# Unscaled grouped queries, their root mean square as the scale of the exponential, and an earlier rotation

## The chip, the core and the metric

The kernel runs on one core of one Trainium2 chip. The core has a matrix engine (TensorE, PE in the rows), a vector engine (VectorE, DVE), a scalar engine (ScalarE, ACT), GpSimd (POOL) and a queue that issues DMA transfers (SyncE, SP). Each engine works through its own program in order, and waits on semaphores that the others raise. The metric is the device time of one execution in microseconds (us), and lower is better.

## What is computed

The reference is a stack of two transformer blocks on 256 tokens of width 1024, in float32. The second block has two layers. In each, a mixer with four branches (Fourier, convolution, grouped-query attention, differential attention) runs over the tokens x and, except in the last layer, over a context of 256 tokens. The change lies in the grouped-query branch and in what stands around it:

```python
def rms_norm_2(x, g):
    x32 = x.astype(jnp.float32)
    y = x32 * lax.rsqrt(jnp.mean(x32 * x32, axis=-1, keepdims=True) + EPS)
    return (y * g.astype(jnp.float32)).astype(x.dtype)
...
def gqa_q(zq, g, cos, sin):
    b, l, _ = zq.shape
    q = rms_norm_2(zq.reshape(b, l, GQA_Q_HEADS, HEAD_DIM), g).transpose(0, 2, 1, 3)
    if cos is not None:
        q = rope(q, cos, sin)
...
def gqa_attend(q, k, v):
    s = jnp.einsum("bhgqd,bhkd->bhgqk", q, k).astype(jnp.float32) * (HEAD_DIM ** -0.5)
    p = jax.nn.softmax(s, axis=-1).astype(v.dtype)
    return jnp.einsum("bhgqk,bhkd->bhgqd", p, v)
...
    y_four = fourier_mix(zf) @ lp["w_four"]
...
    y_gqa = gqa_merge(o_gqa) @ lp["w_gqa"]
    y_diff = diff_merge(o_diff, lp["diff_norm"], lam_init) @ lp["w_diff"]
...
    ys = jnp.stack([y_four, y_conv, y_gqa, y_diff], axis=2)
    return jnp.sum(gates * ys, axis=2) @ lp["w_out"]
```

There are 8 query heads and 2 key heads of 64 columns, 256 tokens, and a convolution of 31 taps over 512 channels. The normalisation divides each query by the root of its mean square over the head, which is one number per token and head.

## The kernel before

The second block runs as four passes (`PASSES`): c0 and x0 in layer 0, c1 and x1 in layer 1, c over the context and x over the tokens. c1 computes keys and values only. x0 and x1 rotate queries and keys (rope); they have a number `rx`, and are called rope passes here. c0, x0 and x1 are full passes with a number `nf`.

**Units.** All large products run in units of 1 MB of weights, 256 output columns each: `conv_u`, `conv_g`, `four`, `q`, `dq`, `dk`, `dv` have two units in a full pass, `kv` one, `gate0` four, `proj0` two, and so on (`schedule()`). A unit's weights are landed by SP, copied by ScalarE into a high half (`split_high`, L426), and VectorE subtracts to get the rest half (`split_rest`, L432); TensorE then makes three products for each chunk (`product`, L849), 48 matmuls in a unit. `split_rest` of a unit needs that the unit two before it is done, since there are two buffers for rest halves.

**Order of the work.** Each engine's program is written out by hand. On VectorE, `linear(name, beside=...)` goes over the units of a product: for each it first makes the w_rest of the next unit, then what `until`, the unit's own output and `beside` name for it. So what stands in `beside` of a unit runs next to that unit's matmuls. On TensorE, `before={...}` names small products that run ahead of a unit.

**Before diff attention, on TensorE (L1384 to L1442).** conv_u, conv_g, four, q, then `fourier_heads` (L1327), kv, `fourier_tokens` (L1336), dq with `turn_v` (L1343) ahead of its second unit, dk with `square_sums` (L1352) ahead of its second, dv. In a rope pass `swap_dq` and `swap_dk` (L1358) stand ahead of gate0[0] and gate0[1], and `swap_qk`, which multiplies queries and key by the half-swapping matrix, ahead of proj0. Banks of the PSUM tile M hold the results of these small products.

**Beside them, on VectorE (L2573 to L2592).** 30 tap rounds of the convolution (`taps`, L2496), one round being four products of 128x256. `mean_squares` (L2468) takes the square sums of queries and key out of PSUM, ScalarE takes the roots (`roots`), and `normed(c)` (L2473, L2475) makes a reciprocal and a product for each of the five chunks: four of queries, one of the key. `rotate_d` (L2528 to L2530) rotates dq and dk, `rotate_q` and `rotated_q` (L2518 to L2522) rotate queries and key beside proj0, and the last two tap rounds follow them.

**Attention.** `attention` runs first for `diff` and then for `gqa`, 16 tasks each. ScalarE and GpSimd split keys, queries and values into high and rest halves (L1556, L827); TensorE makes scores (L1012, or L849 in gqa); VectorE takes the negated maximum (`negative_max`, L2081); ScalarE the exponential with that as bias and a row sum (L1562); VectorE normalises (L2089, L2091 or L2097); TensorE turns the probabilities (L1023), ScalarE and VectorE split them (L1569, L2102). Quarters of gate and proj units fill TensorE's time between. `conv_sums` (L1413) of the first diff task needs all taps. ScalarE enters diff attention behind `d_rot`:

```python
                linear(p + "proj0", None)
                act.wait_ge(v_ready, num + 1)
                if rx is not None:
                    act.wait_ge(d_rot, 3 * rx + 3)
```

## Time and profile before

| what | value |
|---|---|
| median of three runs | 2358.92 us (2355.76 to 2359.42) |
| the profiled execution, its own time | 2358.22 us |
| its span, first to last instruction | 2356.4 us |
| mean granted clock of TensorE | 0.971 of full speed |
| busy share of TensorE, VectorE, ScalarE, GpSimd | 93%, 69%, 43%, 9% |
| chain that ended last, by engine | PE 76%, DVE 14%, ACT 4%, issue 3%, DMA 2%, POOL 1% |

A matmul's record is longer than the distance to the next, since matmuls are pipelined; the pieces of the chain show the pace. The window of c0 from 650 to 787 us holds 137 us with TensorE busy in 130.84 of them; that of x0 from 1190 to 1328 us holds 138 and 123.73; that of x1 from 1794 to 1931 us holds 137 and 123.25. These windows end where the diff attention of the pass begins.

### The profile page before, as it was taken

To read this page: it belongs to the slowest core of one execution; us is meant where nothing else is said; L and a number is where in the kernel's file an instruction comes from. 1 tells how busy PE (TensorE), PEld (TensorE's weight loads), DVE (VectorE), ACT (ScalarE), POOL (GpSimd) and SP (SyncE) were. 2 spreads that over 40 slices of the span, in tenths; PEclk is the share of its full clock that TensorE was granted. 3 is DMA by queue.
4 is the path that set the end of the run, shared out by engine and by line. 5 is a ranking of instruction groups with operands and counts; after the bars stand their busy time and mean duration, and the time that the engine had idled before them with its cause. 6 is when DMAs were issued, how large, how long until landed. Compare 5 with 4: busy or idle time off the path is not lost.

```text
span 2356.4 us, 41646 instructions
## 1 busy us (share of the span) xinstructions
PE 2192.0 (93%) x17181; PEld 2048.3 (87%) x17181; DVE 1618.6 (69%) x2081; ACT 1005.8 (43%) x1189; POOL 206.9 (9%) x201
## 2 busy tenths in 40 slices
PE   8898998999999889999999779999999977999998
PEld 6675996899999878999999668999999976889998
DVE  8887564655588776655578968665467896866554
ACT  4113445543444554433444355444344435544432
POOL 3762003000000110000000110000000011100000
PEclk9999999999999999999999899999999988999999
DMA  7678774565554433455555222455545532234651
GB/s 247 237 282 311 246 271 154 166 197 194 176 168 155 126 108 126 162 186 188 188 175 165 90 72 91 158 164 187 198 152 176 154 108 72 90 126 145 194 196 72
DMA packets 290483, 393.09 MB, mean 167 GB/s; under 512 B 8518, under 2 KB 256668, under 8 KB 283676
## 3 DMA queue, kind: packets, MB, share of 16 engines
q1 hardware_dynamic: 285620, 383.53, 49.6%
q10 hardware_dynamic: 3624, 6.31, 0.8%
q8 instruction: 112, 1.84, 0.3%
q0 software_dynamic: 1088, 1.10, 0.2%
q14 instruction: 39, 0.32, 0.0%
HBM read 387.66 MB, written 3.15 MB: 166 GB/s over the span
## 4 chain that ended last, share of the span: by engine, by line
PE 76%; DVE 14%; ACT 4%; issue 3%; DMA 2%; POOL 1%; DVEq 0%; SPq 0%; ACTq 0%
PE L L849 60%; PE M L849 3%; DVE w_rest L432 3%; PE L L1100 2%; PE M L983 2%; PE L L1086 2%; ACT w_high L426 1%; PE M L1336 1%; DVE work L2601 1%; PE L L1113 1%; DVE work L2473 1%; DMA raw<-in_w_ada 1%; DVE m L1967 1%; PE L L1169 1%; DVE n_rest L1976 1%
## 5 line engine op out<-in xcount | busy, mean ns | idle before, releaser
L849 PE MATMUL L<-n_high,w_high 128*128 128x256 f32 x3360 | 955.8, 284 | 19.9 <-DVE w_rest L432 7.1
L849 PE MATMUL L<-n_rest,w_high 128*128 128x256 f32 x3360 | 939.8, 280 | 0.0
L849 PE MATMUL L<-n_high,w_rest 128*128 128x256 f32 x3360 | 939.7, 280 | 0.0
L432 DVE TENSOR_TENSOR w_rest<-raw,w_high 128x2048 fp32r<-128x2048 f32 x293 | 671.2, 2292 | 231.6 <-PE L L849 225.1
L426 ACT ACTIVATE w_high<-raw 128x2048 fp32r<-128x2048 f32 x293 | 561.1, 1915 | 380.1 <-PE L L849 341.6
L849 PEld LDWEIGHTS L<-n_high,w_high 128*128 128x128 f32 x3360 | 639.9, 190 | 40.9 <-issue 30.7
L849 PEld LDWEIGHTS L<-n_rest,w_high 128*128 128x128 f32 x3360 | 638.4, 190 | 0.6
L849 PEld LDWEIGHTS L<-n_high,w_rest 128*128 128x128 f32 x3360 | 638.0, 190 | 0.0
L849 PE MATMUL L<-hid_high,w_high 128*128 128x256 f32 x768 | 214.8, 280 | 3.1 <-DVEq L2396 3.1
L849 PE MATMUL L<-hid_high,w_rest 128*128 128x256 f32 x768 | 213.8, 278 | 0.0
L849 PE MATMUL L<-hid_rest,w_high 128*128 128x256 f32 x704 | 196.0, 278 | 0.0
L2496 DVE SCALAR_TENSOR_TENSOR work<-work,tapc 128x256 f32<-128x256 f32 x360 | 153.9, 497 | 4.4 <-DVE work L2475 1.7
L849 PEld LDWEIGHTS L<-hid_high,w_high 128*128 128x128 f32 x768 | 144.5, 188 | 4.6 <-issue 4.5
L849 PEld LDWEIGHTS L<-hid_high,w_rest 128*128 128x128 f32 x768 | 144.3, 188 | 0.0
L849 PE MATMUL L<-b_high,w_high 128*128 128x256 f32 x432 | 127.7, 296 | 14.9 <-DVE gate L2031 8.6
L849 PEld LDWEIGHTS L<-hid_rest,w_high 128*128 128x128 f32 x704 | 133.3, 189 | 0.1
L2393 DVE TENSOR_TENSOR gate<-gate,L 128x512 f32<-128x512 f32 x44 | 30.3, 688 | 145.1 <-PE L L849 145.1
L849 PE MATMUL L<-b_rest,w_high 128*128 128x256 f32 x432 | 124.2, 288 | 0.0
L849 PE MATMUL L<-b_high,w_rest 128*128 128x256 f32 x432 | 123.8, 287 | 0.0
L1562 ACT ACTIVATE work<-M,soft 128x512 f32<-128x512 f32 (+1 forms) x104 | 62.6, 602 | 137.4 <-DVE soft L2081 137.3
L827 POOL TENSOR_TENSOR hc_r<-kv,hc_r 128x512 fp32r<-128x512 f32 (+1 forms) x16 | 21.2, 1331 | 1023.3 <-ACT hc_r L1556 1023.3
L849 PEld LDWEIGHTS L<-b_high,w_high 128*128 128x128 f32 x432 | 85.8, 199 | 20.7 <-issue 20.0
(396 smaller groups left out, 2800.4 us busy)
## 6 DMA issues: line engine op xcount, KB each, us to landing
raw<-in_w_in SPq DMA_DIRECT2D x116, 1024.0 KB, 5.5
raw<-in_w_ffn SPq DMA_DIRECT2D x99, 1024.0 KB, 5.3
raw<-in_w_ada SPq DMA_DIRECT2D x32, 1024.0 KB, 6.4
raw<-in_w_out SPq DMA_DIRECT2D x16, 1024.0 KB, 5.3
raw<-in_w_gate SPq DMA_DIRECT2D x11, 1024.0 KB, 5.3
raw<-in_w_up SPq DMA_DIRECT2D x11, 1024.0 KB, 5.4
raw<-in_w_down SPq DMA_DIRECT2D x11, 1024.0 KB, 5.0
work<-in_w_ada SPq DMA_DIRECT2D x8, 1024.0 KB, 7.4
```

What stands on the lines that cost most here:

```text
L426: nc.scalar.activation(w_high[:, u.first % 4, :], raw[:, u.first % 4, :], ACT.Copy).then_inc(high_ready, 1)
L432: nc.vector.tensor_tensor(w_rest[:, u.first % 2, :], raw[:, u.first % 4, :], w_high[:, u.first % 4, :].bitcast(F32), ALU.subtract).then_in ...
L849: ins = mm(dst, a, b, start=first and i == 0, stop=last and i == 2, skip_group_check=skip)
L983: ins = mm(M[:, 0, 0:T], ones[:, :], m[:, c, :], start=c == 0, stop=c == DC - 1)
L1086: ins = mm(bank[:, o * T:(o + 1) * T], w[:, c, o * P:(o + 1) * P], acts[:, c, :], start=c == 0, stop=c == DC - 1)
L1100: ins = mm(bank[:, a * T:(a + 1) * T], acts[:, c, a * P:(a + 1) * P], w[:, c, :], start=c == 0, stop=c == DC - 1)
L1113: ins = mm(L[32 * q:32 * q + 2, 2, :], silu_c[:, kc, :], raw[:, early_slot(i), q * 512:(q + 1) * 512], start=kc == 0, stop=kc == 7, skip_g ...
L1169: ins = mm(L[32 * r:32 * r + 32, 3, 0:T], CT[:, i, 4 * d + c, 32 * r:32 * r + 32], z[:, r, :], start=k == 0, stop=k == 3, skip_group_check ...
L1336: ins = mm(M[:, c // 2, c % 2 * T:(c % 2 + 1) * T], y1[:, c, a, k * P:(k + 1) * P], dft256[:, k, a, :], start=i == 0, stop=i == 3)
L1562: A(exps[i % 3][:, 0:nk], score_bank[x["g"] % 2][:, 0:nk], ACT.Exp, bias=soft[:, x["g"] % 4, 0:1], accum_out=soft[:, x["g"] % 4, 2:3]).the ...
L2393: V.tensor_tensor(hh, sg, L[:, k2, :], ALU.mult).then_inc(dve_step, 1)
L2496: V.scalar_tensor_tensor(acc[:, c, :], conv_in[:, c, bass.ds(k, T)], tapc[:, l, bass.ds(4 * k + c, 1)], acc[:, c, :], ALU.mult, ALU.add).t ...
```

## The change

Queries are no longer normalised before the scores. ScalarE's output of the q units writes the query times its gain (`lam[:, l, 7:8]`) to `qk`, and its square to `dq`, which is free then. New products `q_sums` on TensorE sum the squares over each head with the tokens on the partitions: 16 columns for two halves of tokens and eight heads. ScalarE takes the root (`q_roots`), VectorE the reciprocal (`q_scales`), and `q_scale` holds one factor for each token and head. In gqa attention the exponential reads it as its scale, and the negated maximum is multiplied by it first. The key is normalised as before, alone. In a rope pass the queries are swapped right behind `fourier_tokens` (`swap_q`) and rotated on VectorE beside dq0; the key is swapped ahead of gate0[2] (`swap_k`) and rotated beside gate0[3]. `turn_v` and `square_sums` move ahead of dk0. Tap rounds move to earlier units; in c0 the last is beside gate0[3], in a rope pass the last two stay behind proj0's second merge. `d_rot` counts four events in a rope pass instead of three.

```diff
+        q_scale = sb("q_scale", [P, 2, 8])
...
+                def q_sums():
+
+                    evacuated(pe, p + "q")
+                    pe.wait_ge(four1c, 4 * (nf + 1))
+                    for qt in range(2):
+                        for c in range(HC):
+                            ins = mm(M[:, 3, 8 * qt + 2 * c:8 * qt + 2 * c + 2], dq[:, c, qt * P:(qt + 1) * P], pair_ones[:, 0:P:HEAD],
+                                     start=True, stop=True)
+                    ins.then_inc(qn_sum, 1)
+
                 def turn_v():
                     evacuated(pe, p + "kv")
+                    if full:
+                        pe.wait_ge(qn_root, nf + 1)
+                    if rx is not None:
+                        pe.wait_ge(d_rot, 4 * rx + 1)
                     for a in range(2):
                         ins = nc.tensor.transpose(M[:, 3, a * P:(a + 1) * P], oT[:, 0, a * P:(a + 1) * P], ident[:, :])
                     ins.then_inc(k_ready, 1)
 
                 def square_sums():
 
-                    if full:
-                        pe.wait_ge(branch_ready, 2 + 4 * nf + 1)
+                    if rx is not None:
+                        pe.wait_ge(d_rot, 4 * rx + 1)
                     pe.wait_ge(qk_sq, num + 1)
-                    for c in (range(HC + 1) if full else (HC,)):
-                        ins = mm(M[:, c // 2, c % 2 * T:(c % 2 + 1) * T], pair_ones[:, :], t2[:, c, :], start=True, stop=True)
-                    ins.then_inc(qk_sum, 1)
+                    mm(M[:, 2, 0:T], pair_ones[:, :], t2[:, HC, :], start=True, stop=True).then_inc(qk_sum, 1)
...
+                def swap_q():
+                    pe.wait_ge(qn_root, nf + 1)
+                    swap_halves(qk, HC, 2)
+
                 def swap_dq():
                     evacuated(pe, p + "dq")
-                    pe.wait_ge(qk_ms, num + 1)
+                    pe.wait_ge(branch_ready, 2 + 4 * nf + 1)
                     swap_halves(dq, HC, 0)
 
                 def swap_dk():
                     evacuated(pe, p + "dk")
+                    pe.wait_ge(qk_ms, num + 1)
                     pe.wait_ge(v_ready, num + 1)
                     swap_halves(t1, HC, 2)
 
-                def swap_qk():
+                def swap_k():
                     pe.wait_ge(qk_n, num + 1)
-                    pe.wait_ge(d_rot, 3 * rx + 2)
-                    swap_halves(qk, HC + 1, 0)
+                    pe.wait_ge(d_rot, 4 * rx + 2)
+                    swap_halves(qk[:, HC:HC + 1, :], 1, 0)
...
                     cols_linear(p + "q")
                     fourier_heads()
                     cols_linear(p + "kv")
+                    q_sums()
                     fourier_tokens()
-                    cols_linear(p + "dq", before={1: turn_v})
-                    cols_linear(p + "dk", before={1: square_sums})
+                    if rx is not None:
+                        swap_q()
+                    cols_linear(p + "dq")
+                    cols_linear(p + "dk", before={0: lambda: (turn_v(), square_sums())})
                     rows_linear(p + "dv")
...
                 if rx is not None:
-                    cols_linear(p + "gate0", before={0: swap_dq, 1: swap_dk})
-                    whole_units(p + "proj0", 0, before={0: swap_qk})
-                    pe.wait_ge(d_rot, 3 * rx + 3)
+                    cols_linear(p + "gate0", before={0: swap_dq, 1: swap_dk, 2: swap_k})
+                    whole_units(p + "proj0", 0)
+                    pe.wait_ge(d_rot, 4 * rx + 4)
...
-                    A(exps[i % 3][:, 0:nk], score_bank[x["g"] % 2][:, 0:nk], ACT.Exp, bias=soft[:, x["g"] % 4, 0:1],
-                      accum_out=soft[:, x["g"] % 4, 2:3]).then_inc(expd, 1)
+                    if kind_of(key) == "gqa":
+                        at, scale = 1, q_scale[:, x["qt"], x["h"]:x["h"] + 1]
+                    else:
+                        at, scale = 0, 1.0
+                    A(exps[i % 3][:, 0:nk], score_bank[x["g"] % 2][:, 0:nk], ACT.Exp, bias=soft[:, x["g"] % 4, at:at + 1],
+                      scale=scale, accum_out=soft[:, x["g"] % 4, 2:3]).then_inc(expd, 1)
...
+                def q_out(j, k, u):
+
+                    A(dq[:, 2 * j:2 * j + 2, :], L[:, k % 4, :].rearrange("p (a t) -> p a t", a=2), ACT.Square)
+                    return A(qk[:, 2 * j:2 * j + 2, :], L[:, k % 4, :].rearrange("p (a t) -> p a t", a=2), ACT.Copy, scale=lam[:, l, 7:8])
+
+                def q_roots():
+                    act.wait_ge(qn_sum, nf + 1)
+                    A(q_scale[:, :, :].rearrange("p a h -> p (a h)"), M[:, 3, 0:16], ACT.Sqrt, scale=1.0 / HEAD, bias=flat[:, 2:3]).then_inc(qn_root, 1)
...
-                    out_to(p + "q", qk)
+                    linear(p + "q", q_out)
...
-                linear(p + "kv", kv_out, {} if full else {0: lambda: squares_of(10, hx)})
+                linear(p + "kv", kv_out, {0: q_roots if full else lambda: squares_of(10, hx)})
...
-                           beside={0: fourier_out, 1: squares})
-                beside = {1: roots} if full else {0: lambda: root_of(10), 1: squares}
+                           beside={0: lambda: (squares(), fourier_out())})
+                beside = {0: roots} if full else {0: lambda: root_of(10), 1: squares}
...
-                    V.tensor_reduce(soft[:, x["g"] % 4, 0:1], score_bank[x["g"] % 2][:, 0:nk], AX.X, ALU.max,
-                                    negate=True).then_inc(neg_max, 1)
+                    top = V.tensor_reduce(soft[:, x["g"] % 4, 0:1], score_bank[x["g"] % 2][:, 0:nk], AX.X, ALU.max, negate=True)
+                    if kind_of(key) == "gqa":
+                        link(top)
+                        V.tensor_tensor(soft[:, x["g"] % 4, 1:2], soft[:, x["g"] % 4, 0:1], q_scale[:, x["qt"], x["h"]:x["h"] + 1],
+                                        ALU.mult).then_inc(neg_max, 1)
+                    else:
+                        top.then_inc(neg_max, 1)
...
+                def q_scales():
+                    dve.wait_ge(qn_root, nf + 1)
+                    link(V.reciprocal(q_scale[:, :, :], q_scale[:, :, :]))
...
                 def rotate_q():
-                    dve.wait_ge(qk_rot, 3 * rx + 3)
-                    for b, c0, w in banks:
-                        link(V.tensor_tensor(t2[:, c0:c0 + w, :], M[:, b, 0:w * T].rearrange("p (a t) -> p a t", a=w), bc(1, w), ALU.mult))
-                    link(V.tensor_tensor(qk, qk, bc(0, 5), ALU.mult))
-
-                def rotated_q():
-                    V.tensor_tensor(qk, qk, t2, ALU.add).then_inc(d_rot, 1)
+                    dve.wait_ge(consts_in, 16 * 5)
+                    dve.wait_ge(qk_rot, 4 * rx + 1)
+                    link(V.tensor_tensor(t2[:, 0:HC, :], M[:, 2:4, :].rearrange("p b (c t) -> p (b c) t", c=2), bc(1, HC), ALU.mult))
+                    link(V.tensor_tensor(qk[:, 0:HC, :], qk[:, 0:HC, :], bc(0, HC), ALU.mult))
+                    V.tensor_tensor(qk[:, 0:HC, :], qk[:, 0:HC, :], t2[:, 0:HC, :], ALU.add).then_inc(d_rot, 1)
+
+                def rotate_k():
+                    dve.wait_ge(qk_rot, 4 * rx + 4)
+                    link(V.tensor_tensor(t2[:, HC, :], M[:, 0, 0:T], rope[:, 1, :], ALU.mult))
+                    link(V.tensor_tensor(qk[:, HC, :], qk[:, HC, :], rope[:, 0, :], ALU.mult))
+                    V.tensor_tensor(qk[:, HC, :], qk[:, HC, :], t2[:, HC, :], ALU.add).then_inc(d_rot, 1)
...
-                linear(p + "dq", beside={0: lambda: taps(12, 2), 1: lambda: (v_out(), taps(14, 2))})
-                linear(p + "dk", beside={0: lambda: (fourier_split(), taps(16, 1)), 1: lambda: (mean_squares(), taps(17, 2))})
-                linear(p + "dv", beside={0: lambda: (normed(HC), taps(19, 1)), 1: lambda: (normed(0), taps(20, 1))})
+                linear(p + "dq", beside={0: lambda: (taps(12, 4), q_scales(), rotate_q() if rx is not None else None), 1: lambda: taps(16, 2)})
+                linear(p + "dk", beside={0: lambda: (v_out(), mean_squares(), fourier_split(), taps(18, 1)), 1: lambda: taps(19, 2)})
+                linear(p + "dv", beside={0: lambda: (k_normed(), taps(21, 1)), 1: lambda: taps(22, 2)})
...
                 if rx is not None:
-                    linear(p + "gate0", beside={0: lambda: (rotate_d(0, dq, dq), taps(21, 1)), 1: lambda: (normed(1), taps(22, 1)),
-                                                2: lambda: (rotate_d(1, t1[:, 0:HC, :], kdT[:, :, 0:T]), taps(23, 1)),
-                                                3: lambda: (normed(2), last_norm(), taps(24, 1))})
-                    linear(p + "proj0", four_merged, {0: rotate_q, 1: lambda: (rotated_q(), taps(29, 2))}, until={0: lambda: taps(25, 4)})
+                    linear(p + "gate0", beside={0: lambda: rotate_d(0, dq, dq), 1: lambda: taps(24, 2),
+                                                2: lambda: rotate_d(1, t1[:, 0:HC, :], kdT[:, :, 0:T]),
+                                                3: lambda: (rotate_k(), taps(26, 1))})
+                    linear(p + "proj0", four_merged, {1: lambda: taps(29, 2)}, until={0: lambda: taps(27, 2)})
                 else:
-                    linear(p + "gate0", beside={0: lambda: (normed(1), taps(21, 2)), 1: lambda: (normed(2), taps(23, 2)),
-                                                2: lambda: (last_norm(), taps(25, 2)), 3: lambda: taps(27, 2)})
-                    linear(p + "proj0", four_merged, until={0: lambda: taps(29, 2)})
+                    linear(p + "gate0", beside={0: lambda: taps(24, 2), 1: lambda: taps(26, 2), 2: lambda: taps(28, 2),
+                                                3: lambda: taps(30, 1)})
+                    linear(p + "proj0", four_merged)
```

On TensorE in x0, behind the kv unit; `M<-work` is the Fourier product over tokens. Before, and then now:

```order
L849 MATMUL L<-n_high,w_rest 128x256
L1336 MATMUL M<-work 128x256 x16
L849 MATMUL L<-n_high,w_high 128x256
L849 MATMUL L<-n_rest,w_high 128x256
L849 MATMUL L<-n_high,w_rest 128x256
```

```order
L852 MATMUL L<-n_high,w_rest 128x256
L1349 MATMUL M<-pair_ones,work 128x2 x8
L1339 MATMUL M<-work 128x256 x16
L1373 MATMUL M<-work,swap 128x256 x4
L852 MATMUL L<-n_high,w_high 128x256
```

The query sums (128x2, `q_sums`) stand ahead of the Fourier products now, and the swap of four query chunks behind them, ahead of dq0.

On VectorE in x0, from the last tap round ahead of proj0's first merge on (`m<-gate,L` is a merge of two banks, `work<-M,rope` and `work<-work,rope` are the rotation). Before, and then now:

```order
L2492 REGISTER_ALU
L2492 COMPARE_AND_BRANCH
L2031 SCALAR_TENSOR_TENSOR m<-gate,L 128x512 x2
L2518 TENSOR_TENSOR work<-M,rope 128x512 x2
L2518 TENSOR_TENSOR work<-M,rope 128x256
L2519 TENSOR_TENSOR work<-work,rope 128x1280
L432 TENSOR_TENSOR w_rest<-raw,w_high 128x2048
L2031 SCALAR_TENSOR_TENSOR m<-gate,L 128x512 x2
L2522 TENSOR_TENSOR work<-work 128x1280
```

```order
L2527 REGISTER_ALU
L2527 COMPARE_AND_BRANCH
L2066 SCALAR_TENSOR_TENSOR m<-gate,L 128x512 x2
L434 TENSOR_TENSOR w_rest<-raw,w_high 128x2048
L2066 SCALAR_TENSOR_TENSOR m<-gate,L 128x512 x2
L2527 UNCONDITIONAL_BRANCH
L2527 ISA
```

The rotation of queries and key is gone from between and behind the two merges, and two tap rounds (from the branch on) follow the second merge directly.

On VectorE in the gqa attention of x0, between the two normalisations of diff heads (`work<-work,lam`). Before, and then now:

```order
L2602 SCALAR_TENSOR_TENSOR work<-work,lam 128x512
L2089 RECIPROCAL soft<-soft 128x1
L2091 TENSOR_SCALAR work<-work,soft 128x512
L2617 COPY work<-M 64x256
L2102 TENSOR_TENSOR work_r<-M,work_r 128x4x128
L2081 TENSOR_REDUCE soft<-M 128x1
L2601 RECIPROCAL work<-work 128x512
L2602 SCALAR_TENSOR_TENSOR work<-work,lam 128x512
```

```order
L2636 SCALAR_TENSOR_TENSOR work<-work,lam 128x512
L2129 RECIPROCAL soft<-soft 128x1
L2131 TENSOR_SCALAR work<-work,soft 128x512
L2651 COPY work<-M 64x256
L2142 TENSOR_TENSOR work_r<-M,work_r 128x4x128
L2116 TENSOR_REDUCE soft<-M 128x1
L2119 TENSOR_TENSOR soft<-soft,q_scale 128x1
L2635 RECIPROCAL work<-work 128x512
L2636 SCALAR_TENSOR_TENSOR work<-work,lam 128x512
```

Each reduction is followed by a product of one column with `q_scale` now, ahead of whatever came next.

## Rows read from the trace of the kernel before

**Rows 1.** Chain of waits in order of time, pass c0: start us, us, what.
```profile
773.07 7.35 PE L L849 x48
```
**Rows 2.** Waits, 700 to 790 us (pass c0): us in total, times, longest.
```profile
PE L L849 <- DVE w_rest L432: 2.6, 2, 1.9
PE L L849 <- issue: 2.4, 1, 2.4
...
PE M L1012 <- POOL work_r L827: 1.3, 1, 1.3
```
**Rows 3.** Windows, TensorE alone: stretch, its us, busy (instructions), granted clock, DMA.
```profile
756.88:764.20 7.32, 7.32 (x48) 0.77 0.46 143
```
**Rows 4.** Chain of waits in order of time, pass x0, TensorE.
```profile
1229.42 6.91 PE M L1336 x32
1236.33 5.66 PE L L849 x48
1241.99 0.22 PE M L1343 x2
...
1253.52 2.16 PE M L1352 x10
...
1302.71 4.04 PE M L1358 x10
```
**Rows 5.** Timeline of TensorE, pass x0: start us, us, engine, line, [idle before <-releaser].
```profile
1302.71 1.91 PE L1358 MATMUL M<-work,swap 128*128 128x256 f32 x5 [4.20 <-DVEq L2501]
...
1328.16 0.79 PE L1012 MATMUL M<-hc_r,qd_r 64*128 64x512 f32 x2 [10.04 <-POOL work_r L827]
```
**Rows 6.** Pass x1: a piece of the chain, and waits, 1885 to 1936 us.
```profile
1905.77 4.63 PE M L1358 x10
...
PE M L1012 <- POOL work_r L827: 9.9, 1, 9.9
...
PE M L1358 <- DVEq L2501: 4.2, 1, 4.2
```
**Rows 7.** Timeline of VectorE, pass x0.
```profile
1219.67 3.25 DVE L2496 SCALAR_TENSOR_TENSOR work<-work,tapc 128x256 f32<-128x256 f32 x8
...
1284.40 1.74 DVE L2473 RECIPROCAL work<-work 128x256 f32<-128x256 f32 x1
...
1288.38 2.28 DVE L432 TENSOR_TENSOR w_rest<-raw,w_high 128x2048 fp32r<-128x2048 f32 x1
1290.59 1.22 DVE L2528 TENSOR_TENSOR work<-M,rope 128x1024 f32<-128x1024 f32 x1
...
1323.35 6.78 DVE L2496 SCALAR_TENSOR_TENSOR work<-work,tapc 128x256 f32<-128x256 f32 x8
```
**Rows 8.** Timelines where diff attention starts: GpSimd in x0 and c0, VectorE in c0.
```profile
1324.22 2.93 POOL L827 TENSOR_TENSOR hc_r<-kv,hc_r 128x512 fp32r<-128x512 f32 x2 [424.14 <-ACT hc_r L1556]
1327.11 0.90 POOL L827 TENSOR_TENSOR work_r<-work,qd_r 128x256 fp32r<-128x256 f32 x1
...
782.81 3.48 POOL L827 TENSOR_TENSOR hx_r<-kv,hx_r 128x256 fp32r<-128x256 f32 x2 [353.49 <-ACT hx_r L1556]
...
783.17 2.52 DVE L432 TENSOR_TENSOR w_rest<-raw,w_high 128x2048 fp32r<-128x2048 f32 x1 [0.23 <-DVE m L2031]
```
**Rows 9.** Chain of waits, gqa attention of x0: first and last of its reductions.
```profile
1408.36 0.70 DVE soft L2081
...
1465.62 0.68 DVE soft L2081
```
**Rows 10.** Timelines of VectorE and ScalarE: the nearest rows to the added work.
```profile
1334.93 0.21 DVE L2096 TENSOR_SCALAR soft<-soft,lam 128x1 f32<-128x1 f32 x1
...
1203.55 0.60 ACT L1487 ACTIVATE work<-L 128x512 f32<-128x512 f32 x1 [3.03 <-PE L L849]
...
1261.98 1.28 ACT L1851 ACT_TABLE_LOAD   x1
...
1330.99 0.69 ACT L1562 ACTIVATE work<-M,soft 128x512 f32<-128x512 f32 x1 [5.51 <-DVE soft L2081]
```

38 lines of the change are left out of this document (14 added, 24 removed).

## Prediction

> **What bounds the kernel now.** I read the page's busy shares first (TensorE is busy 93% of the span, in the table above), then the chain of waits in order of time, then TensorE's idle time with what ended it. Nearly all of the span is TensorE at its own pace: a unit of 48 matmuls takes 5.66 us [rows 4]. What an edit outside TensorE can give is its idle time, and the slowed matmuls behind it. The reader should see three such places in the stretch that the change touches.
>
> In c0 TensorE waits twice for the rest half of the weights on VectorE, 2.6 us in total, and once more for 2.4 us put down to issue [rows 2]. I take that third one for the same wait: it stands before the first unit of proj0, whose w_rest VectorE makes last. [...] The last wait of that group, 1.3 us on GpSimd [rows 2], is another matter: it is the start of diff attention, which needs GpSimd's split of the first key.
>
> In x0 the rotation products of L1358 wait 4.20 us for VectorE's last normalisation, and run 4.04 us where ten such instructions at full clock took 2.16 (L1352) [rows 4, 5]. Then diff attention starts 10.04 us late, released by GpSimd [rows 5]. GpSimd had been waiting for ScalarE's splits, and those for `rotated_q`: the rotation's last add stands behind the second proj0 merge on VectorE. x1 repeats it: 4.2 us, a piece of 4.63 us, 9.9 us [rows 6].
>
> Why VectorE is late can be added up for the eight units dk0 to gate0[3] of a rope pass, in prices of [rows 7]: eight w_rest at 2.2 (2.28 with its overlap) are 17.6; nine rounds of four taps at 0.40 (3.25 for eight) are 14.3; five normalisations, each a reciprocal of 1.74 and a product of a tap's form, 11.0; the two rotations of dq and dk 7.4 (three operations of some 1.22 each); the mean squares of 1280 columns 1.5 and the Fourier split 1.2, estimated from the rotation's 1.22 for 1024. That is 53.0 us. TensorE needs 8 x 5.66 + 2.16 + two swaps of four products (8/10 of 2.16 each) = 50.9. VectorE is the bound there, and what is left over, the query rotation, lands on the start of attention. In c0 the same units hold 13 tap rounds and no rotations: 51.9 against 47.5.
>
> **The change, part by part.** *VectorE.* Four of five normalisations and most of the mean squares go; the query's rotation moves to the dq0 step; tap rounds move ahead. The same eight units now hold, in a rope pass, 17.6 + 14.3 + 2.2 (key) + 7.4 + 1.3 (the key's small rotation) + 0.4 + 0.4 + 1.2 = 44.8 us, against 49.8 for TensorE. In c0 it is 42.4 against 45.9. No single step is over 6.2 us, and a w_rest can be 3.4 us late (a unit less 2.28) before TensorE waits. The step that swells is dq0: w_rest, four rounds, the 16-column reciprocal and the rotation, 2.2 + 6.4 + 0.2 + 3.7 = 12.5. Its cover is TensorE's stretch from the end of kv to the end of dq0: query sums, Fourier products 6.91, swap 1.7, unit 5.66, some 16 us [rows 4]. So I let the waits on w_rest and `last_norm` go entirely, with the slow matmuls behind them: c0 2.6 + 2.4 + 1.7 + 1.7 = **8.4**; x0 4.20 + 1.88 = **6.1**; x1 4.2 + 2.47 = **6.7**.
>
> *Start of attention.* With the queries rotated early, ScalarE no longer waits; its splits come right behind its last w_high copy. Let U be the end of the first proj0 unit; the second ends at T = U + 5.7. ScalarE copies w_high (some 1.9) and has the first key half at U + 2.6. GpSimd then needs 2.93 + 0.90 [rows 8], so undisturbed the first score could run at U + 6.6 = T + 0.9. But VectorE's w_rest stands at U + 1.6 to U + 3.8 there, behind two merges. In c0, where it stands at this place already, GpSimd's two key splits of half the width took 3.48, more than the 2.93 of x0's wide ones, and the w_rest itself began 0.23 late [rows 8]. That row is the nearest, so I let the splits wait until U + 3.8: the score at T + 2.1. The wait left is 2.1 instead of 10.04 (9.9): **7.9** in x0, **7.8** in x1. The low end of that wait is 0.9; the high end 3.5, if a second split is held up like c0's. What follows a 2.1 us gap I take at the slow clock, as now, so nothing is gained there.
>
> [...]
>
> *Added on TensorE.* Eight query-sum products with two moving columns, as fp32 two instructions each: 16. Their price is not in the trace: at most the 0.216 of a 256-column instruction (2.16 for ten); below nothing it cannot be, since they are more instructions. Each loads new weights, as the transposes of L1343 do at 0.11 [rows 4], the nearest row, so I take 1.8 us, and eight of ten square-sum instructions go, 1.7. **0.1** more per pass, 1.7 at the high end. *Root.* ScalarE's table load of 1.28 [rows 10] moves to the kv step; sums, load and root are done some 3.4 us behind kv, the swap needs them after 8.7: hidden by the Fourier products. ScalarE's second copy per q unit (0.60) lies in waits of 3.03 us [rows 10].
>
> *Added in gqa attention.* Each of 16 tasks per pass gets a 128x1 product behind its reduction, with a wait between: 0.21 from [rows 10] and 0.04 for the wait, and VectorE's whole queue stands behind it: the next normalisation, the rest halves of the turned probabilities that TensorE waits for, the merges. Four of the 16 reductions are on the chain (first and last in [rows 9]; c0 and x1 have four as well), so 4 x 0.25 = **1.0** per pass. The ends are 0 and 16 x (0.25 + 0.09) = 5.4, where 0.09 is an exponential against a plain copy [rows 10], for the scale that it now reads.
>
> [...]
>
> *Sum.* 8.4 + 6.1 + 6.7 + 7.9 + 7.8 - 3 x 0.1 - 3 x 1.0 = 33.6. The profiled execution took 2358.2 (a span of 2356.4 and 1.8 around it), 0.7 below the median of 2358.92. 2358.2 - 33.6 = **2325** us.
>
> **The rivals.** *gqa pays in full* (14%): 5.4 per pass, 13.2 more, **2338**. For: the queue is strictly in order. Against: only four reductions are on the chain now. *Taps late at attention* (12%): the last eight taps now stand behind the second merge, at T + 1.6. Eight took 3.25, or 6.78 beside GpSimd's splits [rows 7]. At 6.78 the first reduction comes at T + 8.4, 6.3 us after the score instead of 2.1, so 4.2 per rope pass, **2333**. *More comes free* (9%): splits undisturbed and gqa hidden, 2.4 + 3, **2319**. *Slower* (3%): taps at 6.78 / 8 = 0.85 in the whole stretch dq0 to gate0[3]; 15 rounds of four are 27 us more, slack takes 8.9 (5.0 in the eight units, 3.9 in dq), so 18 per pass, and 54 - 34 = 20 over before: **2378**. It decides from 0.74 us a tap. Against it: GpSimd was idle for 424 us before x0's splits [rows 8], and taps there take 0.40. *It doesn't do what it says* (2%): the sums or the root hold the swap until VectorE is as late as now, **2358**.
>
> **How the numbers follow.** The forecast has 60%, its own range 2318 to 2331. With the rivals, 95% lies faster by over 0.2% (4.7 us, about what a measurement of this kernel can tell from no change), 2% within, 3% slower. The range 2314 to 2341 takes in three rivals and the unknown prices (query sums at 0.216: 4.8).
>
> **What would show it.** Right: no wait of L849 on w_rest between kv and proj0 in c0, x0 and x1; rotation products without a 4 us wait; the first L1012 of the rope passes 1 to 3 us behind proj0 and some 14 us earlier after kv; about four of the new products on the chain per gqa. Wrong: the swap waiting on ScalarE's root, the convolution sums waiting on taps, taps well over 0.40 us, or a gqa stretch longer by 3 us or more.

## The result, and the profile of the changed kernel

The changed kernel takes 2344.36 us in the median of four runs (2342.42 to 2346.19); the kernel before takes 2359.17 in four. The ratio is 0.9939, with a 95% interval of 0.9914 to 0.9963. It is faster, as forecast, but by 14.8 us where 33.6 were forecast, and it lies above the range of 2314 to 2341. The profiled execution took 2345.94 (a span of 2344.1).

The page of the changed kernel begins like this (busy us, share of the span, instructions):

```profile
span 2344.1 us, 41787 instructions
## 1 busy us (share of the span) xinstructions
PE 2201.4 (94%) x17205; PEld 2059.1 (88%) x17205; DVE 1589.0 (68%) x2104; ACT 1008.1 (43%) x1198; POOL 205.9 (9%) x202
```

The stretch that the prediction spoke of did what it said, and rather more. These are TensorE's waits in c0 (700 to 786 us), x0 (1225 to 1330) and x1 (1820 to 1925), which answer to [rows 2, 5, 6]:

```profile
PE M L1015 <- POOL work_r L830: 0.5, 1, 0.5
...
PE M L1015 <- POOL work_r L830: 1.6, 1, 1.6
PE M L1436 <- DVEq L2536: 1.0, 1, 1.0
...
PE M L1436 <- DVEq L2536: 1.7, 1, 1.7
PE M L1015 <- POOL work_r L830: 1.6, 1, 1.6
```

No wait on w_rest is left, and none on a normalisation. The waits of 10.04 and 9.9 us at the start of diff attention are 1.6 us. New is a wait of the convolution's sums (L1436, L1413 before) for the last taps, 1.0 and 1.7 us.

The chain of x0 (start us, us, what), answering to [rows 4]:

```profile
1226.68 5.65 PE L L852 x48
1232.33 1.68 PE M L1349 x16
1234.01 7.01 PE M L1339 x32
1241.03 1.73 PE M L1373 x8
1242.76 11.31 PE L L852 x96
1254.06 0.22 PE M L1360 x2
1254.28 0.43 PE M L1368 x2
1254.71 21.78 PE L L852 x192
1276.50 1.73 PE M L1373 x8
1278.22 5.46 PE L L852 x48
1283.68 1.73 PE M L1373 x8
1285.40 5.66 PE L L852 x48
1291.06 0.43 PE M L1373 x2
1291.49 22.84 PE L L852 x192
```

TensorE runs from the kv unit to the end of proj0 without a gap. The query sums (L1349) take 1.68 us, where 1.8 were estimated. From the end of kv to the first score it is 1232.33 to 1315.89, 83.6 us, where it was 1229.42 to 1328.16, 98.7 us [rows 4, 5]: 15.2 less. In x1 it is 15.0 less (98.6 to 83.6), and in c0 9.2 (86.2 to 77.1). That is 39.4 us, more than the 36.6 that the prediction has for these stretches. **So the missing gain was not lost up to the first scores.** Most of it went into stretches that the diff does not touch. The longest of them is the second half of x1's feed-forward, 11 units in one piece of the chain. It stands at the end of the execution, first before, then now:

```profile
2279.57 60.10 PE L L849 x528
```

```profile
2263.95 63.60 PE L L852 x528
```

The same 528 matmuls take 3.5 us more, without a wait in between. The windows of TensorE over these two stretches have the granted clock at 1.00 (stretch, its us, busy of PE and of PEld with instructions, granted clock, DMA share, GB/s). Before, and then now:

```profile
2282.00:2337.00 55.00, 55.00 (x487) 55.00 (x486) 1.00 0.33 116
```

```profile
2266.00:2324.00 58.00, 58.00 (x485) 58.00 (x485) 1.00 0.32 110
```

One matmul comes 113.8 ns behind the other before, and 120.5 ns now. The rows of single matmuls show it too (start us, us, what). Two rows that are ten apart, in this piece and in proj0 of x0, before:

```profile
2299.83 0.28 PE L849 MATMUL L<-hid_rest,w_high 128*128 128x256 f32 x1
...
2300.96 0.28 PE L849 MATMUL L<-hid_high,w_rest 128*128 128x256 f32 x1
```

```profile
1307.01 0.28 PE L849 MATMUL L<-b_high,w_high 128*128 128x256 f32 x1
...
1308.18 0.28 PE L849 MATMUL L<-b_rest,w_high 128*128 128x256 f32 x1
```

and now:

```profile
2299.78 0.28 PE L852 MATMUL L<-hid_rest,w_high 128*128 128x256 f32 x1
...
2300.98 0.28 PE L852 MATMUL L<-hid_high,w_rest 128*128 128x256 f32 x1
```

```profile
1302.76 0.28 PE L852 MATMUL L<-b_rest,w_high 128*128 128x256 f32 x1
...
1303.96 0.28 PE L852 MATMUL L<-b_high,w_rest 128*128 128x256 f32 x1
```

That is 113 and 117 ns a matmul before, 120 and 120 now. The table has all such rows in the traces of the two profiled executions: for each matmul of a weight tile (w_high or w_rest) with one of the tiles named, the time from the start of the matmul before it to its own start, where that is 108 to 124 ns, so that waits and slow clocks drop out. The averages in ns are:

| weight products with | before | changed | share at 119 ns or more, before and changed |
|---|---|---|---|
| n_high, n_rest (9,700) | 115.1 | 115.2 | 5%, 8% |
| hid_high, hid_rest (2,224) | 115.5 | 120.0 | 6%, 99% |
| b_high, b_rest (1,130 such pairs of 1,296 products) | 114.8 | 119.6 | 5%, 85% |

By these averages the two groups of tiles cost some 2,224 x 4.5 ns + 1,296 x 4.8 ns = 16 us, an estimate, since the 4.8 is the average of the 1,130 pairs. What n, hid and b are made of and how they are multiplied is not in the diff. What is in it is a line that the prediction passed over: `q_scale = sb("q_scale", [P, 2, 8])`, 64 bytes in each partition, declared between `soft` and `rstd`. In the two built programs the tiles stand in the order of their declaration: rstd, m, gate, hid, b and work stand 64 bytes further than before, and raw, w_high, w_rest and n stand where they stood. w_high begins at byte 49,280 of each partition and w_rest at 82,048, both 128 past a multiple of 256; n_high at 98,624, 64 past one; hid_high and b_high, which take turns at one place, began at 182,592, 64 past one, and now begin at 182,656, 128 past one.

### The profile page after: what moved, and what is told of

Read it like the earlier page. It is cut to its first block, busy times and chain, and to the rows that moved or that the text cites. A ratio compares the mean times of both kernels' runs of the same rounds, so it can differ in the third digit from the quotient of the medians.

```text
span 2344.1 us, 41787 instructions
## 1 busy us (share of the span) xinstructions
PE 2201.4 (94%) x17205; PEld 2059.1 (88%) x17205; DVE 1589.0 (68%) x2104; ACT 1008.1 (43%) x1198; POOL 205.9 (9%) x202
## 4 chain that ended last, share of the span: by engine, by line
PE 80%; DVE 11%; ACT 4%; issue 2%; DMA 2%; ACTq 0%; POOL 0%; DVEq 0%
PE L L852 64%; PE M L852 3%; PE L L1103 2%; DVE w_rest L434 2%; PE M L986 2%; PE L L1089 2%; ACT w_high L428 1%; PE M L1339 1%; DVE work L2635 1%; DVE m L2002 1%; PE L L1116 1%; DMA raw<-in_w_ada 1%; PE L L1172 1%; DVE n_rest L2011 1%; DVE soft L2116 1%
## 5 line engine op out<-in xcount | busy, mean ns | idle before, releaser
L2531 DVE SCALAR_TENSOR_TENSOR work<-work,tapc 128x256 f32<-128x256 f32 x360 | 146.9, 477 | 1.0 <-DVE m L2066 1.0
L2116 DVE TENSOR_REDUCE soft<-M 128x1 f32<-128x512 f32 (+1 forms) x104 | 58.3, 580 | 44.9 <-PE M L1015 24.6
```

The lines of the kernel that those rows point to most:

```text
L2116: top = V.tensor_reduce(soft[:, x["g"] % 4, 0:1], score_bank[x["g"] % 2][:, 0:nk], AX.X, ALU.max, negate=True)
L2531: V.scalar_tensor_tensor(acc[:, c, :], conv_in[:, c, bass.ds(k, T)], tapc[:, l, bass.ds(4 * k + c, 1)], acc[:, c, :], ALU.mult, ALU.add).t ...
```

## The experiments

All ratios are against the kernel before on the same chip, whose median lay between 2356.67 and 2362.98 there. The last columns are the average distances of matmuls in ns, as above, and where tiles begin within 256 bytes.

| run | ratio, 95% interval | n | hid | b | weights; n; hid and b begin at |
|---|---|---|---|---|---|
| changed kernel | 0.9939 (0.9914 to 0.9963) | 115.2 | 120.0 | 119.6 | 128; 64; 128 |
| e1_scale_in_gap | 0.9857 (0.9839 to 0.9876) | 115.5 | 116.0 | 115.6 | 128; 64; 64 |
| e2_before_64 | 1.0058 (1.0041 to 1.0075) | 115.3 | 120.0 | 119.7 | 128; 64; 128 |
| e3_after_256 | 0.9864 (0.9847 to 0.9880) | 115.8 | 116.0 | 116.3 | 128; 64; 64 |
| e4_after_128 | 0.9865 (0.9841 to 0.9888) | 114.5 | 115.6 | 117.7 | 128; 64; 192 |
| e5_all_64 | 0.9855 (0.9820 to 0.9891) | 115.0 | 116.5 | 115.0 | 192; 128; 128 |
| e6_all_at_0 | 1.0034 (1.0016 to 1.0053) | 118.7 | 119.0 | 118.7 | 128; 0; 0 |
| e7_four_more | 0.9926 (0.9902 to 0.9950) | 115.7 | 115.5 | 115.8 | as e1 |
| e8_taps_sooner | 0.9813 (0.9783 to 0.9844) | 115.5 | 115.5 | 115.6 | as e1 |
| e9_rotate_late | 0.9900 (0.9868 to 0.9933) | 115.1 | 115.4 | 115.3 | as e1 |
| e10_no_scale | 0.9823 (0.9788 to 0.9858) | 115.2 | 115.5 | 115.8 | as e1 |
| e11_at_96 | 1.0007 (0.9992 to 1.0023) | 118.3 | 118.3 | 118.3 | 128; 96; 96 |
| e12_at_32 | 1.0000 (0.9984 to 1.0016) | 118.0 | 118.3 | 117.9 | 128; 32; 32 |

### Is it the place of the tiles? (e1 to e4)

The kernel before already has two tiles that nothing uses, `ahead_of_n` (192 bytes) and `behind_n` (832), on either side of n. e1 puts q_scale into the second:

```diff
-        q_scale = sb("q_scale", [P, 2, 8])
+        q_scale = behind_n[:, 0:16].rearrange("p (a h) -> p a h", a=2)
```

> The changed kernel, with q_scale put into 64 of the 832 unused bytes of the tile behind_n, so that every other tile stands where it stood before the change. Theory A (place): what took back half of the expected gain is that q_scale, declared ahead of rstd, pushes hid_high, hid_rest, b_high, b_rest and work 64 bytes further, and that products with a weight tile and one of the four then run at a distance of 120 ns instead of 113 to 118 (2224 products with hid at 120.0 against 115.5 ns on average, 1296 with b at 119.7 against 114.8: 9.9 + 6.4 = 16 us). A expects those averages back at 115 to 116 and a time of 2328 us (2344.4 - 16; 2325 to 2332). Theory B (order): the distance of two products settles on one of these values by the order and timing of the program, wherever the tiles stand. B expects hid and b at 119 to 120 as in the changed kernel and 2344 us (2341 to 2347).

e2 is the counterpart: no instruction of the change, only its 64 bytes, in the kernel before.

```diff
         soft = sb("soft", [P, 4, 4])
+        idle = sb("idle", [P, 16])
```

> The kernel before, with an unused tile of 64 bytes a partition declared between soft and rstd; no instruction is added or moved. Theory A (place) expects products with hid_high, hid_rest, b_high and b_rest at 119 to 120 ns apart instead of 115, and 2375 us (2359 + 16; 2371 to 2378). Theory B (order) expects no change: 2359 us (2355 to 2362), with hid and b at 115.

The same piece of the chain in e1 and then in e2:

```profile
2256.63 60.10 PE L L852 x528
```

```profile
2292.91 63.60 PE L L850 x528
```

e1 took 2329.41 us (2325.60 to 2335.22) and e2 2375.22 (2373.63 to 2377.60), both as theory A said (e2 on a chip where the kernel before takes 2362.98, so 12 to 14 us more and not quite 16). The theory of order falls from both sides: with the change's order and the old places the piece takes 60.10, with the old order and the new places 63.60. The 64 bytes cost the changed kernel 15 to 19 us (by the medians and by the ratios of it and e1), and the kernel before 0.58% of 2359, 13.7 us. The 60.10 alone would not carry this, since a piece can take more at the old places too (62.44 in e5, last section); the averages of the table do.

e3 and e4 ask which places are slow, with an unused tile of 192 and of 64 bytes behind q_scale:

```diff
         q_scale = sb("q_scale", [P, 2, 8])
+        idle = sb("idle", [P, 48])    # e4: 16
```

> The changed kernel with an unused tile of 192 bytes behind q_scale, so that hid_high and b_high stand 256 bytes further than before the change instead of 64. Theory A (place) has two forms. A1: what counts is the place within 256 bytes, which is that of before again (64 past a multiple of 256; the changed kernel has 128, which is also that of the weight tiles): hid and b at 115, 2328 us. A2: any move from where they stood costs: 2344 us. Theory B (order): 2344 us, hid and b at 120.

> The changed kernel with an unused tile of 64 bytes behind q_scale, so that hid_high and b_high stand 128 bytes further than before the change, 192 past a multiple of 256. Theory A in the form that only the same place as the weight tiles (128 past a multiple of 256) is slow: hid and b below 118 on average and 2326 to 2334 us. Theory A in the form that every place other than that of before is slow, and theory B: hid and b at 119 to 120, 2344 us (2341 to 2348).

Both recover the gain. 256 bytes further is as good as the old place (0.9864 against e1's 0.9857, hid at 116.0 ns in both), so the place within 256 bytes counts here (A1). At 192 the moving tiles are as far behind the weights as they were ahead of them at 64, and hid is as fast there, 115.6 ns; b is at 117.7. That is no third value of the place: at 64 apart a product follows at one of two paces (last section), and 96% of e4's products with b kept the slower one.

### Places, or places against the weights? (e5, e6, e11, e12)

e5 moves everything by 64 bytes, weights included; e6 moves n, hid and b to multiples of 256 bytes. e11 and e12 do the like for 96 and 32 past one, in the kernel of e8 (below).

```diff
+        idle = sb("idle", [P, 16])                 # e5, ahead of raw
         raw = sb("raw", [P, RAW, UNIT])
...
-        ahead_of_n = sb("ahead_of_n", [P, 48])
+        ahead_of_n = sb("ahead_of_n", [P, 32])     # e6; e11: 56, e12: 40
...
-        behind_n = sb("behind_n", [P, 208])
+        behind_n = sb("behind_n", [P, 224])        # e6; e11: 200, e12: 216
...
         soft = sb("soft", [P, 4, 4])
+        idle = sb("idle", [P, 48])                 # e6; e11: 8, e12: 56
```

> The changed kernel with q_scale in the unused bytes as in e1, and an unused tile of 64 bytes ahead of the first weight tile, so that all large tiles stand 64 bytes further together: weights at 192 past a multiple of 256, n_high, hid_high and b_high at 128. Distances between tiles are those of e1, absolute places are not. Theory A3: what is slow is a moving tile and a weight tile at the same place within 256 bytes. It expects e1's time, 0.986 of before (0.984 to 0.988), and n, hid and b at 115 to 116 ns. Theory A4: 128 past a multiple of 256 is a slow place by itself. It expects n, hid and b all at 119 to 120: 9,900 products with n at 4.7 ns more and the 16 us of hid and b, 0.986 + 62/2359 = 1.012 of before.

> e1 with n_high, n_rest, hid and b moved to multiples of 256 bytes (weights stay at 128 past one, so the two are as far apart as they can be within 256). Theory A3 (only the same place is slow) expects e1's time, 0.986 of before (0.983 to 0.989), averages of 114 to 117 ns. A theory A5, in which the distance of two products falls the further the two places lie apart, expects nearly all products of n, hid and b at 113: some 14,000 products at 2 to 2.5 ns less, 28 to 35 us, 0.972 of before.

> e8 with n, hid and b at 96 past a multiple of 256 bytes, weights at 128: 32 bytes apart within 256. So far 0 apart gave 120 ns, 64 apart on either side 115 to 116, 128 apart 118.8. Theory P (the place within 128 bytes counts, and half of 128 apart is best) expects averages between 115.5 and 120 and 0.984 to 0.994 of before. Theory Q (only the same place within 128 is slow): 115 to 116 ns and e8's 0.981.

> e8 with n, hid and b at 32 past a multiple of 256 bytes, weights at 128: 96 apart within 256. Theory P (the place within 128 bytes counts, and half of 128 apart is best) expects what e11 gives, between 115.5 and 120 ns and 0.984 to 0.994 of before. Theory Q (only the same place within 128 is slow): 115 to 116 ns and e8's 0.981. If e11 and e12 differ, the distance counts within 256 and with its sign.

e5 settles the first question. n, hid and b stand at 128, where hid and b had 120.0 and 119.6 ns in the changed kernel; the weights stand at 192; the averages are 115.0 to 116.5 ns, and the time is e1's (0.9855 and 0.9857). It is the place of the moving tile against that of the weights. e6 refutes both forms that were put forward. As far apart as possible within 256 bytes, at 118.7 to 119.0 ns, is nearly as slow as together. e11 and e12 agree with each other, on either side (117.9 to 118.3 ns), and are nearly as slow as e6. So the distance counts almost only within 128 bytes (119 ns at 128 apart is not quite the 120 of the same place), and of the distances tried 64 apart is the one good one. Theory P had that right, but it expected 0.984 to 0.994 at 32 and 96 apart, and both kernels are at 1.000: e11 loses 0.019 against e8, as much as e6 against e1. The single distances say why it is no even slope: at 64 apart 28% to 74% of the products of n, hid and b come less than 115 ns behind the one before (3% with b in e4), at every other distance tried 1.4% at most.

The size fits roughly: e6 is 0.0177 above e1, 42 us, and 9,700 x 3.2 + 2,224 x 3.0 + 1,296 x 3.1 ns is 42 us. For e11 the same sum over e8 gives 37 us of 46 measured. The spans of the profiled executions differ by less, 31.3 and 32.0 us; those of e1 and e8 were the slowest of their runs, and e6's mean granted clock is 0.983 where e1's is 0.978. The last 528 matmuls, in e6 and then in e11:

```profile
2285.36 62.91 PE L L853 x528
```

```profile
2275.17 62.73 PE L L853 x528
```

### Was the rotation the gain at the start of attention? (e9)

e9 is e1 with the queries swapped ahead of proj0 and rotated between its two merges (the numbers of the semaphores follow):

```diff
-                    if rx is not None:
-                        swap_q()
...
-                    whole_units(p + "proj0", 0)
+                    whole_units(p + "proj0", 0, before={0: swap_q})
...
-                linear(p + "dq", beside={0: lambda: (taps(12, 4), q_scales(), rotate_q() if rx is not None else None), 1: lambda: taps(16, 2)})
+                linear(p + "dq", beside={0: lambda: (taps(12, 4), q_scales()), 1: lambda: taps(16, 2)})
...
-                    linear(p + "proj0", four_merged, {1: lambda: taps(29, 2)}, until={0: lambda: taps(27, 2)})
+                    linear(p + "proj0", four_merged, {0: rotate_q, 1: lambda: taps(29, 2)}, until={0: lambda: taps(27, 2)})
```

> e1 with one part undone: in rope passes the queries are swapped ahead of proj0 again and rotated between proj0's two merges, on VectorE which otherwise does what it does in e1. Theory S (the start of attention, 15.7 of the 33.6 us of the prediction, comes from the early rotation): ScalarE's splits wait for the rotation's last add, some 4.5 us behind its start in e1, and GpSimd's splits follow; the first score 5 to 8 us later behind proj0 in x0 and x1, 10 to 16 us in all, 0.991 of before (0.990 to 0.993). Theory R (with four normalisations gone VectorE is early enough anyway, and the place of the rotation is worth nothing): 0.985 to 0.987, as e1.

The timelines of e9 in x0, of VectorE, GpSimd and TensorE at the start of attention:

```profile
1307.47 1.23 DVE L2545 TENSOR_TENSOR work<-work 128x1024 f32<-128x1024 f32 x1
...
1309.49 3.76 POOL L830 TENSOR_TENSOR hc_r<-kv,hc_r 128x512 fp32r<-128x512 f32 x2 [414.50 <-ACT hc_r L1573]
...
1314.26 0.80 PE L1015 MATMUL M<-hc_r,qd_r 64*128 64x512 f32 x2 [5.50 <-POOL work_r L830]
```

The first score waits 5.50 us instead of 1.70 in e1, 5.52 in x1. GpSimd's first split begins 0.8 us behind the rotation's last add, as the prediction read it in the kernel before. So the chain from the last add over ScalarE and GpSimd to the score is real: 3.8 us a pass, where 5 to 8 were expected. e9's ratio is 0.0043 above e1's, 10 us, of which these waits are 7.6. Its interval reaches from theory R to theory S, so it is the waits that decide between them: for S, at less than the 10 to 16 us that it expected. They do not reach the 10.04 of [rows 5]. e9 adds ahead of w_rest and the second merge, where the kernel before added behind both with a VectorE that was late already. The other 4.3 to 4.5 us a pass may come from that; no run tried it.

### What the product in gqa attention costs (e7, e10)

```diff
                         link(top)
+                        for _ in range(4):         # e7
+                            link(V.tensor_tensor(soft[:, x["g"] % 4, 1:2], soft[:, x["g"] % 4, 0:1], q_scale[:, x["qt"], x["h"]:x["h"] + 1],
+                                                 ALU.mult))
                         V.tensor_tensor(soft[:, x["g"] % 4, 1:2], soft[:, x["g"] % 4, 0:1], q_scale[:, x["qt"], x["h"]:x["h"] + 1],
                                         ALU.mult).then_inc(neg_max, 1)
...
-                        at, scale = 1, q_scale[:, x["qt"], x["h"]:x["h"] + 1]
+                        at, scale = 0, 1.0         # e10, and top.then_inc(neg_max, 1) alone behind the reduction
```

> e1 with four more linked products of the negated maximum by q_scale in each gqa task, which write the same column again. In e1 one takes 0.16 us and 0.03 to the next, so a task's reduction is 0.76 us later and VectorE's queue with it. The prediction's step (four of the 16 reductions of a pass are on the path) expects 4 x 0.76 x 3 passes = 9 us over e1, 0.990 of before. If all are on it: 36 us, 1.001. If the queue hides them, under 3 us: 0.986 to 0.987. The last case would say that the one product of the change costs nothing that can be measured.

> e8 without the scale in gqa attention: the exponential has the scale 1 and the bias straight from the reduction, and the 16 products of a pass are gone. This leaves the normalisation of the queries out of what is computed. The prediction's step expects 1.0 us less in each of three passes than e8, 0.980 of before; if all 16 products and the exponentials' scale were on the path, 16 us less, 0.975; if the queue hides them, e8's 0.981. The stretches of gqa attention in x0 and x1 (96 to 98 us in e1 to e8) tell it more closely than the time.

In the changed kernel the chain of gqa attention in x0 has four products (L2119), answering to [rows 9]; the first is

```profile
1398.89 0.70 DVE soft L2116
1399.59 0.02 issue
1399.62 0.17 DVE soft L2119
1399.79 0.02 issue
1399.81 0.88 ACT work L1589 x2
```

and all four are 0.41 us together, in c0 and x1 the same within 0.01. With e7's four more, the chain of the same place reads

```profile
1395.45 0.70 DVE soft L2116
1396.15 0.02 issue
1396.18 0.17 DVE soft L2120
...
1396.93 0.02 issue
1396.95 0.17 DVE soft L2122
```

and five reductions are on it in x0 and in x1, six in c0, with all that they drag. 16 x 0.76 is 12.2 us; the ratio says 16 (0.0069 over e1), where 9 were expected. From the first reduction of gqa attention to the last rest half of turned probabilities, e7 takes 7.8, 4.4 and 4.2 us more than e1 in c0, x0 and x1, 16.4 in all; in c0 and x0 the granted clock is also at 0.50 for 6.8 and 3.4 us more. So the place on the path is right, and the queue does not hide 0.76 us a task.

The time of e10, without the product and the scale, can't be told from e8's: 0.9823 and 0.9813, with intervals 0.007 and 0.006 wide. The stretches say more. From the same first reduction to the same last rest half, e10 takes 71.5, 87.2 and 85.6 us in c0, x0 and x1, and e8 72.5, 88.0 and 85.9, with the clock at 0.50 equally long in each pair (6.8, 10.2 and 6.8 us). That is 2.2 us for product and scale in three passes, in one execution of each, where the prediction's step has 3.0. The scale itself shows in ScalarE's rows of the changed kernel (duration min/median/max ns):

```profile
L1589 ACT ACTIVATE work<-M,soft x56: 455/675/690, 392.8 to 1978.7; 128x512 f32<-128x512 f32 x32, 128x256 f32<-128x256 f32 x24
...
L1589 ACT ACTIVATE work<-M,soft,q_scale x48: 550/774/790, 851.8 to 2075.5; 128x512 f32<-128x512 f32 x32, 128x256 f32<-128x256 f32 x16
```

An exponential that reads a scale beside its bias took 774 ns in the median here, 99 more than the 675 of one with a bias alone; in both groups the median is one of 512 columns.

### A kernel that beats both (e8)

In e1 VectorE idles 1.88 us behind the queries' rotation in dq0, and 1.92 behind the taps of gate0[1]. Each holds one tap round, so none has to follow the second merge:

```diff
+                more = 1 if rx is not None else 0
-                linear(p + "dq", beside={0: lambda: (taps(12, 4), q_scales(), rotate_q() if rx is not None else None), 1: lambda: taps(16, 2)})
+                linear(p + "dq", beside={0: lambda: (taps(12, 4), q_scales(), (rotate_q(), taps(16, 1)) if rx is not None else None),
+                                         1: lambda: taps(16 + more, 2)})
...
-                    linear(p + "gate0", beside={0: lambda: rotate_d(0, dq, dq), 1: lambda: taps(24, 2),
+                    linear(p + "gate0", beside={0: lambda: rotate_d(0, dq, dq), 1: lambda: taps(25, 3),
...
-                    linear(p + "proj0", four_merged, {1: lambda: taps(29, 2)}, until={0: lambda: taps(27, 2)})
+                    linear(p + "proj0", four_merged, until={0: lambda: taps(29, 2)})
```

> e1 with the last two tap rounds of a rope pass taken from behind proj0's second merge: one goes behind the rotation of the queries in dq0, where VectorE of e1 idles 1.88 us, one into gate0[1], where it idles 1.92; rounds between are numbered on. Theory T (taps late at attention, a rival of the prediction): in x0 of e1 the first reduction starts 3.4 us behind the first score's end, and the convolution's sums wait 0.61 us more and run at the slow clock, 3.78 instead of 1.89, both for these rounds of 3.76 us. It expects the first reduction some 3 us earlier and 2 to 4 us less in each rope pass: 4 to 8 us, 0.983 of before (0.982 to 0.984) where e1 had 0.986. Theory U (something else is next): TensorE waits as long for the exponential and the turned probabilities, under 1 us a pass: 0.985 to 0.987.

VectorE in x0 of the changed kernel, from the second merge on, and then of e8:

```profile
1314.41 1.52 DVE L2066 SCALAR_TENSOR_TENSOR m<-gate,L 128x512 f32<-128x512 f32 x2 [1.72 <-PE L L852]
1316.41 3.63 DVE L2531 SCALAR_TENSOR_TENSOR work<-work,tapc 128x256 f32<-128x256 f32 x8 [0.48 <-DVE m L2066]
1320.19 1.29 DVE L2116 TENSOR_REDUCE soft<-M 128x1 f32<-128x512 f32 x2 [0.15 <-DVE work L2531]
```

```profile
1300.12 1.52 DVE L2066 SCALAR_TENSOR_TENSOR m<-gate,L 128x512 f32<-128x512 f32 x2 [1.60 <-PE L L852]
1302.70 1.29 DVE L2116 TENSOR_REDUCE soft<-M 128x1 f32<-128x512 f32 x2 [1.05 <-PE M L1015]
```

The reduction now waits for the score. TensorE's windows from there on, in the changed kernel (a piece of gate1, the convolution's sums) and then in e8 (scores, gate1 and sums):

```profile
1316.80:1319.15 2.35, 2.35 (x14) 0.64 0.13 50
1320.15:1323.93 3.78, 3.78 (x9) 0.50 0.00 0
```

```profile
1301.73:1308.00 6.27, 6.27 (x44) 1.00 0.19 72
```

In the changed kernel the granted clock falls to 0.50 of full speed, and the sums take 3.78 us; in e8 it stays at 1.00. Theory T put this on the taps, and the other runs speak against it: e3, e4, e6 and e7 have e1's order here and keep 1.00 in x0, and e10 in x1 and e12 in x0 have e8's order and fall to 0.50. The late reduction is the taps': it starts 4.3 us behind the start of the first score in every kernel with e1's order and 0.97 in e8. From 24 matmuls ahead of the first score to the first turned probabilities (L1026), e8 takes 11.37 us in x0 and 11.38 in x1, and e7, which has e1's order of work here and a granted clock of 1.00 as e8 has, 14.72 and 14.74. That is 6.7 us for both; the ratios of e8 and e1 differ by 0.0044, 10 us, with intervals that allow for either and touch each other. e8 takes 2318.78 us (2312.69 to 2324.23), 0.9813 of before, against 0.9939 for the changed kernel and 0.9857 for e1.

## Why the prediction was right and where it failed

**Waits on w_rest and the slow matmuls behind them: right.** They are gone in c0, x0 and x1, and the rotation's products run at a granted clock of 1.00, 1.73 us for eight. In c0 the forecast has twice 1.7 us for two slow units, 7.35 us [rows 1] and 7.32 at a granted clock of 0.77 [rows 3], against 5.66 [rows 4]; the chain of the changed kernel has no such unit there, and the 480 matmuls from dk to proj0 take 55.91 us.

**Start of attention: right in kind and nearly in size.** The wait left is 1.57 to 1.61 us, where 2.1 were taken between 0.9 and 3.5. GpSimd's splits were the reason. Beside VectorE's w_rest, the two key splits took 3.90 us in the changed kernel, and a third one of the same form, behind them, 1.28:

```profile
1311.17 3.90 POOL L830 TENSOR_TENSOR hc_r<-kv,hc_r 128x512 fp32r<-128x512 f32 x2 [413.23 <-ACT hc_r L1579]
...
1315.71 1.28 POOL L830 TENSOR_TENSOR work_r<-kv,work_r 128x512 fp32r<-128x512 f32 x1
```

The w_rest ran from 1310.40 to 1312.69, 1.52 us of it beside the splits, and against twice 1.28 they lost 1.34, nearly the whole of that time. The forecast's score at T + 2.1 took it so, with splits that wait until the w_rest ends. The 2.93 that the prediction took from [rows 8] for undisturbed splits was not that: VectorE's taps ran beside them [rows 7]. No run shows the first splits of a rope pass free of both, and so none shows the 2.4 us that a rival has for undisturbed splits in both passes. How much of the gain is the rotation's place is shown only in part: e9 gives 3.8 us a pass of the 8.1 to 8.3 by which the waits fell from the kernel before to e1, and the rest is argued.

**Query sums: right**, 1.68 us for 1.8.

**gqa attention: right in place, and about right in size.** Four products a pass are on the chain, as forecast, at 0.10 each, so 0.4 of the 1.0 a pass. With the exponentials' scale, e10 against e8 puts it at 2.2 us in three passes, where the prediction has 3.0.

**Taps late at attention, a rival with 12%: it came true in part.** The first reduction starts 4.3 us behind the first score, where the forecast had 2.1 and the rival 6.3, so that 2.2 of its 4.2 us a pass are lost against the kernel before. With the taps elsewhere, 3.35 a pass are gained (e8). The rival's price of 6.78 us for eight taps was too high: GpSimd's last split ends at 1316.99, 0.58 us behind their start, and they took 3.63.

**The sum of these steps is right, in part by luck.** e1, which has every instruction of the change and the old places, has a ratio of 0.9857: 33.7 us of 2359 (29 to 38 by its interval), where the prediction has 33.6. Inside it, 4.4 us that the forecast did not charge for the late taps stand against 1.3 us more gained up to the first scores (37.9 in e1, 36.6 forecast) and 0.8 charged too much for gqa attention.

**What failed is the step that was not written: "a unit of 48 matmuls takes 5.66 us" was carried over as a constant.** The change was gone through instruction by instruction, and its declaration of a tile of 64 bytes was not among the parts. It costs 15 to 19 us (e1 against the changed kernel), almost all of it outside the stretches that the prediction looked at (only 288 of the products with b, those of proj0, lie in them, 1.4 us), and no rival held it. The trace of before had the sign: it has pieces at 5.46 us for 48 (60.10 for 528) beside those at 5.66, so that the pace of a unit is no constant, though it did not say that the place decides. The code had another: two tiles that nothing uses, on either side of n, which put n at the same place within 256 bytes as hid and b.

## What to carry to other kernels

A new tile of 64 bytes moved all that is declared behind it here, and that cost 15 to 19 us. Look where the operands of the hot matmuls begin, before and after, and put small tiles where nothing large follows or into a gap. When a gain is missing, compare first a long stretch that the change doesn't touch: 63.60 us instead of 60.10 for the same 528 matmuls without a wait was the sign here of a price on some 3,500. And when a queue has been cleared, look at what still stands behind its last deadline; two idle places of 1.9 us elsewhere took the last taps here and were worth 3.35 us in each pass.

## What was not expected of the hardware

**The place of a moving tile against the weights'.** In these runs the distance of two matmuls of 128x256 depends on where their moving and weight tiles begin within 128 bytes: 119.6 to 120 ns at the same place, 118.7 to 119.0 where they are 128 apart, 117.9 to 118.3 at 32 and 96 apart, 114.5 to 117.7 at 64 apart, each an average of a group of products. What in the chip makes it so is not shown.

**A second level in the good places.** With the same tiles at the same places and the granted clock at 1.00, a long piece can still run at either of two paces. In the kernel before, 21 units of the feed-forward's first half read, in c0 and in x0,

```profile
990.39 118.99 PE L L849 x1008
...
1559.74 114.54 PE L L849 x1008
```

which is 118.0 and 113.6 ns a matmul. e8 has them the other way round, 114.53 in c0 and 118.99 in x0. The last 528 matmuls of e5, at a good distance, took 62.44 us, 118.3 ns each. Each execution has four such pieces, one in the first block and one in each of c0, x0 and x1, and with n at 64 apart each of them has one of two lengths, 4.45 us apart. So times of one kernel spread by some microseconds, and comparisons of single executions have to leave such pieces out. At 64 apart the averages of the table are mixtures of the two: in the kernel before 61% of the products with n come less than 115 ns behind the one before, and nearly all others 117 to 120. At the other distances the faster pace all but disappears. What chooses between the two is open.

**The clock behind a short wait.** e1 and e8 both wait 1.70 us ahead of the first score of x0. In e1 the granted clock falls from 1.00 to 0.50 of full speed 1.1 us behind the start of that score, in e8 it does not. The taps do not decide it: e3, e4 and e7 have e1's order, wait 1.70 us as well and keep 1.00 there, and e10 in x1 has e8's order and falls to 0.50, 1.6 us behind the score. Its cause stays open.
